# A new layout of all inputs and a fifteenth slot for expert weights in a two-layer backbone step

## The edit

Every input is arranged ahead of the launch as the chip wants it: one contiguous run for each partition. Tokens, vectors and old keys arrive turned, the mask is already in the attention's bias windows, and several small tables are one. The first ring block that needs it is loaded in two halves, and so is the fourth modulation block. Outputs leave in the chip's layout and are put in order afterwards. The wide selection table shrinks from 1024 columns to 8 and is broadcast on the chip; two buffers go; the room holds a second spare slot.

```diff
-SLOTS = 14
+SLOTS = 15
...
-C_ROPE = C_SEL + 8 * P
-C_NAMASK = C_ROPE + 2 * P
-C_PRIO4 = C_NAMASK + GRID_W
+C_ROPE = C_SEL + 8
+C_PRIO4 = C_ROPE + 2 * P
...
-def interleaved(k, run):
-
-    first = k // run * run * P + k % run
-    return slice(first, first + (P - 1) * run + 1, run)
+def features(k):
+
+    return slice(k * P, (k + 1) * P)
...
-        spare = sb("spare", [P, CHUNK])
+        spare = sb("spare", [P, 2, CHUNK])
...
-                 over("slot10", "caug", 0, [P, CHUNK], F32)[:], spare[:], ring_half(0, 0), ring_half(0, 1)]
+                 over("slot10", "caug", 0, [P, CHUNK], F32)[:], spare[:, 0], ring_half(0, 0), ring_half(0, 1), spare[:, 1]]
...
+            sp.dma_start(vT[:].rearrange("p d n -> p (d n)"), a["vectors"]).then_inc(vecs_loaded, 16)
             sp.dma_start(cst[:, 0:C_FIRST], a["constants"][:, 0:C_FIRST]).then_inc(const_loaded, 16)
-
-            sp.dma_start(xrow[:, 0, :], a["x_prompt"][0]).then_inc(x_loaded, 16)
-            sp.dma_start(xrow[:, 1:3, :], a["x_sample"][0].rearrange("(t p) d -> p t d", p=P)).then_inc(x_loaded, 16)
...
-                        src = w_mod[which[0], :, :, which[1] * 512:(which[1] + 1) * 512]
+                        src = a["w_mod"][which[0], which[1]]
...
-                    sp.dma_start(ring[:, i % RING, :].rearrange("p (k n) -> p k n", k=KT), src
-                                 ).then_inc(ly.ring_loaded[i % RING], 16)
+                    first = 0
+                    if ly.first and name in (("mod", 0, 3), ("in", "mq")):
+                        first = CHUNK
+                        sp.dma_start(ring[:, i % RING, 0:first], src[:, 0:first]
+                                     ).then_inc(mod_lower_loaded if kind == "mod" else mq_lower_loaded, 16)
+                    sp.dma_start(ring[:, i % RING, first:], src[:, first:]).then_inc(ly.ring_loaded[i % RING], 16)
+                    if ly.first and i == 0:
+                        sp.dma_start(xT[:].rearrange("p k n -> p (k n)"), a["x"]).then_inc(x_loaded, 16)
...
-                    kt = (FF // P if which == "D" else KT) // 2
                     w = a[{"G": "w_gate", "U": "w_up", "D": "w_down"}[which]][ly.number]
-                    run = 2 if which == "D" else FEATURE_RUN
-                    sp.dma_start(slots[slot].rearrange("p (k n) -> p k n", k=kt // run),
-                                 w[bass.ds(expert, 1), upper * kt * P:(upper + 1) * kt * P
-                                   ].rearrange("e (k p r) n -> p (e k) (r n)", p=P, r=run)
+                    sp.dma_start(slots[slot], w[bass.ds(expert, 1), upper].rearrange("e p n -> p (e n)")
                                  ).then_inc(loaded, 16)
...
-            pe.wait_ge(x_loaded, 32)
-            for k in range(KT):
-                for t in range(TILES):
-                    mm = pe.transpose(ps[k][:, t * P:(t + 1) * P], xrow[:, t, k * P:(k + 1) * P], ident)
-                mm.then_inc(x_turned, 1)
...
-                def old_keys():
-                    pe.wait_ge(ly.smalls_loaded, 16 * SMALLS)
-                    p = begin("old_keys")
-                    for i in range(2):
-                        mm = pe.transpose(p[:, i * P:(i + 1) * P], cachek[:, i * P:(i + 1) * P], ident)
-                    done(mm, "old_keys")
...
-                                mm = pe.matmul(out, part[:, t, interleaved(k, FEATURE_RUN)], selected[t],
+                                mm = pe.matmul(out, part[:, t, features(k)], selected[t],
...
-                        rel3 = relb[:].rearrange("p h j w -> p (h j) w")
-                        na_mask = cst[:, C_NAMASK:C_NAMASK + GRID_W]
-                        link(dve.tensor_tensor(rel3, rel3, na_mask[:, None, :].broadcast_to((P, 4 * RELBIAS_DIFFS, GRID_W)),
-                                              ALU.add))
...
+def in_blocks(w, width):
+
+    lead, (rows, columns) = w.shape[:-2], w.shape[-2:]
+    n = len(lead)
+    w = w.reshape(*lead, rows // P, P, columns // width, width)
+    return w.transpose(*range(n), n + 2, n + 1, n, n + 3).reshape(*lead, columns // width, P, rows // P * width)
+
+
+def expert_chunks(w):
+
+    depth, experts, rows, columns = w.shape
+    w = w.reshape(depth, experts, 2, rows // 2 // P, P, columns).transpose(0, 1, 2, 4, 3, 5)
+    return w.reshape(depth, experts, 2, P, rows // 2 // P * columns)
```

More of the change, by code:

```diff
@@ L39 @@
 EPS = 1e-6
-GATE_LOADS, SMALLS = 7, 8
+SMALLS = 5
 RING = 4
 CHUNK = 2048
-SLOTS = 14
+SLOTS = 15
 PAIRS = 8
@@ L98, in mixing_steps @@
     steps += [("by_feature", 8), ("by_feature", 9), ("by_token", "kvp", 0), ("by_token", "nv", 1), ("by_token", "nv", 2)]
-    steps += mods[2:3] + [("gate_columns",), ("old_keys",)] + [("by_token", "mv", t) for t in range(3)] + mods[3:4]
+    steps += mods[2:3] + [("gate_columns",)] + [("by_token", "mv", t) for t in range(3)] + mods[3:4]
     steps += [("context_scores",), ("turn", 0), ("turn", 1), ("turn", 2), ("turn", 3), ("scores", 0), ("turn", 4),
@@ L146, in constant_table @@
         t[:, C_ROPE + half * P + 64:C_ROPE + (half + 1) * P] = np.sin(ang)
[L147 to L151, removed]
     t[:, C_PRIO4:C_PRIO4 + 4] = np.arange(4, 0, -1)
@@ L461, in __init__ @@
         self.smalls_loaded = s("smalls_loaded")
-        self.relb_loaded = s("relb_loaded")
+        self.smalls = SMALLS - (number > 0)
         self.stored = s("stored")
@@ L606, in build @@
         std = sb("std", [P, NT])
-        wgate = sb("wgate", [P, KT, 16])
-        wgp = sb("wgp", [P, KT, 32])
+        early = sb("early", [P, E_WIDTH])
+        wgp = early[:, 0:E_GBIAS].rearrange("p (k n) -> p k n", k=KT)
         gate_parts = mixT[:, 1, :]
[L610 to L613, removed]
+        wroute = early[:, E_WROUTE:E_RBIAS].rearrange("p (k n) -> p k n", k=KT)
+        gbias = early[:, E_GBIAS:E_GBIAS + 1]
+        rbias = early[:, E_RBIAS:E_WIDTH]
+        m0 = early[0:64, E_M0:E_M0 + 1]
         rows = mixT[0:64, 2:8, :]
@@ L741, in build @@
         ps = [ctx.enter_context(nc.psum_tensor(f"ps{b}", [P, 512], F32)) for b in range(BANKS)]
[L743 to L746, removed]
+        const_loaded, x_loaded, vecs_loaded, set_once, csil_ready, mod_ready = (
+            sem(n) for n in ("const_loaded", "x_loaded", "vecs_loaded", "set_once", "csil_ready", "mod_ready"))
+        mod_lower_loaded, mq_lower_loaded = (sem(n) for n in ("mod_lower_loaded", "mq_lower_loaded"))
         pads_ready = sem("pads_ready")
@@ L820, in first_free @@
                     elif n == 10:
-                        sp.wait_ge(ly.stored, 16 * 4)
-                    elif n == 11:
+                        sp.wait_ge(ly.stored, 16 * 3)
+                    elif n in (11, 14):
                         if not ly.first:
                             last = layers[ly.number - 1]
-                            last.wait_chunk_read(sp, max(n for n in range(STATIC) if slot_of(n) == 11))
+                            last.wait_chunk_read(sp, max(m for m in range(STATIC) if slot_of(m) == n))
                     else:
@@ L882, in _ @@
         def _(pool):
[L884 to L922, removed]
-                                       bass.AP(a["na_rpb"].tensor, base,
-                                               [[31, RELBIAS_DIFFS], [-1, GRID_W], [1, GRID_W]])
-                                       ).then_inc(windows_written, 16)
@@ L926, in _, with load, late_loads @@
-            pool.wait_ge(windows_written, 16 * 8 * DEPTH)
-            pool.dma_start(relb[:], bias_windows[0]).then_inc(layers[0].relb_loaded, 16)
+            def load(ly, dst, src):
+                pool.dma_start(dst, src).then_inc(ly.smalls_loaded, 16)
+            def late_loads(ly):
+                load(ly, gbc[:], a["norm_rows"][ly.number])
+                load(ly, caug[:].rearrange("p r n -> p (r n)"), a["old_state"][ly.number])
+                load(ly, relb[:].rearrange("p h j w -> p (h j w)"), a["bias_windows"][ly.number])
@@ L928, in _ @@
+            first = layers[0]
+            pool.dma_start(early[:, 0:E_CACHEV], a["early"][0, :, 0:E_CACHEV]).then_inc(first.gates_loaded, 16)
+            first.bk.wait_full(pool, ("mq", 0))
+            load(first, early[:, E_CACHEV:], a["early"][0, :, E_CACHEV:])
+            load(first, kct[:].rearrange("p i n -> p (i n)"), a["old_keys"][0])
+            late_loads(first)
             for ly in layers:
@@ L961, in _ @@
                                        ).then_inc(ly.shifts_ready, 1)
-                pool.wait_ge(ly.kv_stored, 16 * 2)
-                pool.wait_ge(ly.stored, 16 * 4)
+                pool.wait_ge(ly.kv_stored, 16)
+                pool.wait_ge(ly.stored, 16 * 3)
                 if d + 1 < DEPTH:
-                    pool.wait_ge(ly.jobs_ready, ly.number + 1)
-                    small_loads(layers[d + 1])
-                    pool.dma_start(relb[:], bias_windows[d + 1]).then_inc(layers[d + 1].relb_loaded, 16)
+                    after = layers[d + 1]
+                    bk.wait_full(pool, "lgT")
+                    bk.wait_drained(pool, "shift_logits")
```

(109 more changed lines are left out.)

90 lines of the change are left out of this document (26 added, 64 removed).

## What the kernel has to compute

```python
def adaln_params(cvec, w_mod, b_mod):
    m = jax.nn.silu(cvec) @ w_mod + b_mod          # w_mod (2, 1024, 6144)
    ...
def latent_layer(x, mods, ...):
    sh1, sc1, g1, sh2, sc2, g2 = mods
    h = rmsnorm(x, ln1_g) * (1 + sc1) + sh1
    (cb, cc, ch), (nq, nk, nv), (mq, mk, mv), mo, ig, fg = project(h, w_in, ml_gate_b)
    conv_o = cb * short_conv(cc * ch, conv_w)
    na_o = neighbourhood_attention(nq, nk, nv, k_ctx, v_ctx, na_rpb)
    ml_h, _, _, _ = mlstm_bidir(axial_rope(mq), axial_rope(mk), mv, ig, fg, C0, n0, m0)
    ml_o = mlstm_readout(ml_h, mo, ml_norm_g)
    x = x + g1 * merge(conv_o, na_o, ml_o, w_out)
    h2 = rmsnorm(x, ln2_g) * (1 + sc2) + sh2
    x = x + g2 * hier_moe(h2, w_rg, b_rg, w_re, b_re, w_gate, w_up, w_down)
    return x
def hier_moe(...):                                 # 16 experts, 1024 -> 512 -> 1024
    ...
    a = jax.nn.silu(jnp.einsum('nd,edf->nef', x, w_gate)) * jnp.einsum('nd,edf->nef', x, w_up)
    y = jnp.einsum('nef,efd->nd', a * gates[..., None].astype(a.dtype), w_down)
```

## Baseline

| | us |
|---|---|
| median of 3 runs | 1096.09 (1093.64 to 1098.29) |
| span of the profiled execution | 1093.5 |
| TensorE (PE) busy | 1045.2 (96%) |
| VectorE (DVE) busy | 378.9 (35%) |
| ScalarE (ACT) busy | 255.8 (23%) |
| HBM read | 298.41 MB |

### Profiler output for the unedited kernel

The page is one execution under the profiler, slowest core; times in us unless marked ns, Lnnn a source line. Parts: engine busy times, 40 slices in busy tenths (PEclk is TensorE's granted clock), DMA queues, the critical chain, the costliest instruction groups (busy, mean ns, idle before and its releaser), DMA issues.

```text
span 1093.5 us, 15622 instructions
## 1 busy us (share of the span) xinstructions
PE 1045.2 (96%) x6158; PEld 580.5 (53%) x6158; DVE 378.9 (35%) x1121; ACT 255.8 (23%) x567; POOL 59.1 (5%) x81
## 2 busy tenths in 40 slices
PE   3899989999999999999989999899899999999996
PEld 2446645677565445444434565557656543445444
DVE  4323023257262324113362300524826322312335
ACT  2130113334232111111143001332523211111114
POOL 1122100002002000000010000000100000000001
PEclk8999999999999999999999999999999999999998
DMA  9967653279809999999992444625660999999991
GB/s 341 368 167 200 231 210 131 78 279 350 314 33 370 391 413 412 413 414 414 412 346 77 154 164 154 232 78 184 206 237 12 383 359 413 412 413 414 413 410 70
DMA packets 92764, 302.67 MB, mean 277 GB/s; under 512 B 5789, under 2 KB 6161, under 8 KB 84369
## 3 DMA queue, kind: packets, MB, share of 16 engines
q1 hardware_dynamic: 88848, 293.83, 70.6%
q0 software_dynamic: 3584, 7.71, 3.1%
q10 hardware_dynamic: 256, 0.09, 0.0%
HBM read 298.41 MB, written 4.99 MB: 277 GB/s over the span
## 4 chain that ended last, share of the span: by engine, by line
PE 90%; DVE 5%; DMA 2%; ACT 1%; issue 1%; SPq 0%; ACTq 0%; DVEq 0%
PE ps L1544 20%; PE ps L1067 18%; PE ps L1600 10%; PE ps L1077 10%; PE ps L1252 8%; PE ps L1367 5%; PE ps L1007 3%; PE ps L1394 2%; PE ps L1396 2%; PE ps L1340 1%; DMA ring<-in_w_in 1%; DVE xT L2302 1%; DMA ring<-in_w_mod 1%; PE ps L1217 1%; DMA ring<-in_x_sample 1%
## 5 line engine op out<-in xcount | busy, mean ns | idle before, releaser
L1067 PE MATMUL ps<-ring,hT 128*128 128x512 f32 (+1 forms) x480 | 197.5, 569 | 3.3 <-DMA ring<-in_w_in 2.0
L1544 PE MATMUL ps<-ring,arena 128*64 128x512 f32 x608 | 168.4, 592 | 0.0
L1067 PEld LDWEIGHTS ps<-ring,hT 128*128 128x128 f32 x480 | 90.8, 191 | 102.7 <-issue 92.7
L1544 PE MATMUL ps<-slot,arena 128*64 128x512 f32 x352 | 129.8, 593 | 0.0
L2302 DVE SCALAR_TENSOR_TENSOR xT<-ps,modT,xT 128x128 f32<-128x128 f32 (+1 forms) x288 | 97.4, 409 | 64.4 <-PE ps L1252 55.5
L1077 PE MATMUL ps<-hT,ring 128*128 128x384 f32 x320 | 105.5, 488 | 0.0
L1544 PEld LDWEIGHTS ps<-ring,arena 128*64 128x64 f32 x608 | 53.8, 137 | 86.4 <-issue 86.4
L1252 PE MATMUL ps<-mixT,ring 128*128 128x384 f32 x256 | 83.4, 487 | 1.6 <-ACT mixT L1881 1.6
L1077 PEld LDWEIGHTS ps<-hT,ring 128*128 128x128 f32 x320 | 60.1, 190 | 41.9 <-issue 2.1
L2556 DVE TENSOR_TENSOR hT<-ps,arena 128x512 f32<-128x512 f32 x16 | 11.1, 692 | 184.3 <-PE ps L1544 184.3
L1600 PE MATMUL ps<-slot,arena 128*64 128x512 f32 x208 | 72.0, 597 | 0.0
(11 more groups left out here) (381 smaller groups left out, 1207.6 us busy)
## 6 DMA issues: line engine op xcount, KB each, us to landing
ring<-in_w_mod SPq DMA_DIRECT2D x24, 2048.0 KB, 12.6
ring<-in_w_up SPq DMA_DIRECT2D x40, 1024.0 KB, 14.6
ring<-in_w_gate SPq DMA_DIRECT2D x36, 1024.0 KB, 12.2
ring<-in_w_down SPq DMA_DIRECT2D x32, 1024.0 KB, 13.6
ring<-in_w_in SPq DMA_DIRECT2D x14, 2048.0 KB, 12.8
slot<-in_w_down SPq DMA_DIRECT2D x26, 1024.0 KB, 12.9
slot<-in_w_gate SPq DMA_DIRECT2D x24, 1024.0 KB, 12.6
slot<-in_w_up SPq DMA_DIRECT2D x20, 1024.0 KB, 14.5
```

What stands on the lines that cost most here:

```text
L1067: mm = pe.matmul(p[:, 0:n], hT[:, k, t * P:(t + 1) * P], w[:, k, c0:c0 + n], start=(k == 0), stop=(k == KT - 1))
L1544: mm = pe.matmul(out[which][64 * s:64 * s + 64, :], xg[:, k, cols[s]], w[i][:, k % 4, :], start=(k == 0), stop=(k == KT - 1))
```

## Timing with the edit

Run time went down by 0.9%.

The changed kernel takes 1085.62 us (median of 4 runs, 1084.29 to 1087.14) against 1095.94 us; the ratio is 0.991, with a 95% interval from 0.9891 to 0.9928. The profiled execution was the longest of the four (1087.14 us), and its span is 1084.8 us against 1093.5, so the two traces differ by 8.7 us.

What follows compares the result with a forecast made beforehand. The prediction took TensorE to bound the kernel, busy in almost every slice. From 1096.1 us it took 6.6 for the start and 1.4 for small work, nothing for the slot: 1088 us, 1083 to 1092.5 in 8 of 10 cases.

Steps and rivals of the forecast that it cites:

- Small VectorE work: Four transpositions of old keys at 0.19 us each, and small VectorE work, were together to give about 1.4 us.
- The start, 6.6 us by an earlier projection: At the kernel's start, the first projection was to begin at about 30.5 to 31 instead of 37.63 us, saving 6.6.
- 26.7, 1 and 2.5 us: Fourth modulation chunk landed at about 26.7 us, then 1 of matmuls and 2.5 for turn, gains and first normalised tile.
- The pieces, not the amount, cost time: Early slices, DMA nine tenths busy, move 341 and 368 GB/s against 413 in the expert stage, so pieces cost time.
- The tokens queued behind one block still come in time: Inputs queued behind one chunk land near 11.5 us; five us of squares and three of sums still finish in time.
- The fifteenth slot gives nothing: In the expert stage no chunk is late, so another slot only lets transfers run further ahead; it was given nothing.
- The way to end slower: Second layer's first ring loads wait for last expert pair's chunks, exposing a 12.8 us landing: 1101 us; slower had 0.06.

## Review

### Why the prediction was right, and where its steps missed

The forecast was 1088 us, within 1083 to 1092.5, from three terms: 6.6 us at the start, 1.4 us for small work, nothing for the slot. The measured time is 1085.62 us. The direction and the place were right; two terms were mis-sized, and the reason given for the larger one was only a part of it. That the sum came within 2.4 us is in part luck: a pass of VectorE gave 4 us more than its term, a stretch at half clock in the second layer's norm happened to be missing (1.7 us), and some 5 us were lost again at places that the forecast did not have.

**The main cause** is two gains of like size. The start ends 5.8 us earlier (the gate sums, the second product that reads the normed tokens, begin at 40.49 instead of 46.26 us), and VectorE's pass over the bias windows, 2.02 us in each layer, no longer holds up TensorE: with that pass alone put back the kernel took 1092.7 us, its trace 3.4 us longer in the first layer and 2.0 in the second around the attention's scores. About 5 us of this are lost again at other places of the profiled execution.

**"Small VectorE work" and the turns of old keys, 1.4 us: mis-sized.** The keys gave 0.3 us in the first layer. The pass over the bias gave 5.4. The forecast counted it as small work, but the pass stood directly ahead of the work on the context's scores that empties the bank for the next turn. A wait of 1.24 us for VectorE and 1.34 us for ScalarE could be read there in the trace before. In the first layer 1.3 to 1.5 us of it came through the clock: after the idle time it fell from the upper to the lower of TensorE's two levels, and twelve matmuls took 2.82 us instead of 1.53. The Trainium skill's page "TensorE: Matmul & The Clock Gate" (Part 1: The HAM clock gate) names the same two levels, 1.2 and 2.4 GHz; the trace agrees with 0.5 and 1.0 of full speed. In the second layer the same two waits left the clock at the upper level, so that part is luck of the execution.

**The start, 6.6 us by an earlier projection: mis-sized.** The projection begins 4.2 us earlier, not 6.6 to 7. (The forecast's own terms, 26.7, 1 and 2.5 us, add up to 30.2 and not to the 30.5 to 31 that it used; the projection began at 33.45.) The fourth modulation block was forecast for 26.7 us at 413 GB/s; its second half landed at 28.06. The rate was as forecast, since 10.1 MB had moved by 26.7 us (380 GB/s over that stretch), but a part of that was a small table of 0.27 MB and the projection's blocks, issued from 23.71 us. TensorE then went on only at 29.58, 1.5 us after the landing, and the forecast had no term for that. It had stopped six matmuls before it needs that half, and the idle time ended 1.45 us after a 16 KB packet of the instruction queue. From there to the projection it took 3.9 us, against 3.5 forecast. A further 1.6 us of gain came unforeseen: before, the engine idled for 2.04 us ahead of the first projection, and its first matmuls ran at half clock; now all of them run at the full clock.

**"The pieces, not the amount, cost time": right for the transfers, but not the whole of the start.** With the streams of weights put back into the old pieces alone, the rate from 10 to 20 us fell from 436 to 390 GB/s and the fourth modulation block's last half landed 2.75 us later, yet the projection began only 1.1 us later, since TensorE idles until 29.58 us anyway. With the tokens turned on TensorE alone, for which they lie in that block's place in the ring and its load is issued at 13.51 instead of 3.82 us, the half landed 1.4 us later and the projection began 0.8 us later; in runs with the same transfers as the changed kernel it landed between 28.06 and 29.17, so this 1.4 is little above their spread. With both, and the two split blocks whole, the block landed at 31.09 and the projection began 3.7 us later, at 37.13 against 37.63 in the kernel before. The Trainium skill's page "DMA: Bandwidth & Descriptors" (Specifications) puts the smallest transfer at line rate at 512 B. By that rule runs of 2 KB would cost nothing; the measured 390 against 436 GB/s decide here, and they do cost something.

**The tokens queued behind one block still come in time: right.** They landed at 13.3 us, not 11.5, and TensorE was through the sums of squares and into the fourth modulation block before that block's last half landed.

**The fifteenth slot gives nothing: right.** With 14 slots the kernel took 1086.01 us, and no expert matmul waited for a transfer with either number.

**The way to end slower** (the second layer's first blocks wait for chunks of the last pair): it did not come. That layer's first projection waits 1.37 us for VectorE, as before (1.30), and for no block.

**Not foreseen: idle time in which TensorE waits for instructions.** Besides the 1.59 us at the fourth modulation block there are 2.06 us in the first layer and 0.73 in the second, each where the fourth expert pair begins, at a jump over the loop for overflowing experts, with data and bank ready. With 14 slots they stayed (1.84 and 1.03 us), so the slot isn't their cause. With 24 idle transpositions added ahead, which moved the code, the profiled execution still had them (1.03 and 1.80 us), and the stop at the modulation block came 24 matmuls earlier. In the eight traces together 17 idle times have no releaser, and each ends 1.4 to 1.7 us after a 16 KB packet of the instruction queue has ended. In the five passages of the fourth pair without an idle time, the two of the kernel before among them, that packet had ended 2.2 us or more before TensorE got there. The Trainium skill's page "Runtime: NRT & Kernel Launch" (Instruction fetch mechanics) says that a taken branch to a page not yet held waits for a DMA fetch of that page. The trace agrees with a wait for such a packet; that the jump brings it on is not shown, as the program has no jump at the modulation block. Why the packet came earlier in the kernel before stays open.

### What to carry to other kernels

Before an engine with a low busy share is called slack, follow what it does just ahead of the bottleneck's next wait: 2 us of VectorE cost 2.0 to 3.4 us of TensorE here. When a transfer is made faster, read its landing as well as the work behind it, since another wait can hide the difference: a block that landed 2.75 us later moved the projection by 1.1 here. And price an idle time of the matmul engine with the matmuls behind it, since they may run at the lower clock.

### What the runs showed of the hardware

Single waits of 1.2 to 2.2 us were followed in several traces by matmuls at half clock, and in others not: the same 1.64 us at the layers' boundary left the clock at 1.00 before and at 0.66 over 5 us after. Loads of 2 MB with one run per partition moved 436 GB/s from 10 to 20 us where runs of 2 KB moved 390. And TensorE's idle times without a releaser, 0.3 to 2.1 us, all 17 in eight traces, ended 1.4 to 1.7 us after a 16 KB packet of the instruction queue; at one jump of its program such an idle time was there in 11 of 16 passages, so two traces can differ by 3 us at that place alone.
